# Differential attention: the sums of a head's squares by two fp32r products instead of one in fp32

## What was changed

The head's output is squared twice by ACT, once rounded to fp32r (`sq_hi`) and once whole (into `rt`); DVE subtracts the one from the other (`sq_lo`), and TensorE multiplies both with ones in fp32r, into the same bank. Some calls stand one slot or step later than before, and `ones` is now made by a rounding copy.

```diff
-        ones = ph.sb("ones", [P, P], F32)
+        ones = ph.sb("ones", [P, P], F32R)
+        sq_hi, sq_lo = ([place(f"squares_{n}_{g}", [P, HALF], at + 2 * j, F32R) for g, at in enumerate((0, 28))]
+                        for j, n in enumerate(("hi", "lo")))
...
# ACT, square(h, g)
+                    act.activation(sq_hi[g][:, :], ps[O_BANK[g]][:, :], ACT.Square)
                     act.activation(rt[:, :], ps[O_BANK[g]][:, :], ACT.Square).then_inc(s["o_copied"], 1)
...
# ACT, scores
-                        if slot == 1 and tail:
+                        if slot == 2 and tail:
                             rstd(h - 1, 1)
...
# ACT, values
-                        if n == 12:
+                        if n == 13:
                             rstd(h, 0)
...
# DVE
-                dve.memset(ones[:, :], 1.0)
+                dve.memset(rt[:, 0:P], 1.0).then_inc(s["squares_lo"], 1)
+                dve.wait_ge(s["squares_lo"], 1)
+                dve.tensor_copy(ones[:, :], rt[:, 0:P]).then_inc(s["squares_lo"], 1)
...
+                def squares_lo(h, g):
+                    dve.wait_ge(s["o_copied"], 2 * (2 * h + g) + 3)
+                    dve.tensor_tensor(sq_lo[g][:, :], rt[:, :], sq_hi[g][:, :].bitcast(F32), ALU.subtract)\
+                       .then_inc(s["squares_lo"], 1)
...
# DVE, scores
+                    if tail:
+                        squares_lo(h - 1, 1)
                     for qb in range(8):
...
# DVE, values
-                        if n == 13:
+                        if n == 11:
+                            squares_lo(h, 0)
+                        if n == 14:
                             gated(h, 0)
...
                 heads(dve, scores, values)
+                squares_lo(LAST, 1)
                 gated(LAST, 1)
...
# PE
                 def squares(h, g):
-                    pe.wait_ge(s["o_copied"], 2 * (2 * h + g) + 3)
-                    pe.matmul(ps[SS_BANK[g]][:, :], ones[:, :], rt[:, :], start=True, stop=True)\
+                    pe.wait_ge(s["squares_lo"], 2 * h + g + 3)
+                    pe.matmul(ps[SS_BANK[g]][:, :], ones[:, :], sq_hi[g][:, :], start=True, stop=False)
+                    pe.matmul(ps[SS_BANK[g]][:, :], ones[:, :], sq_lo[g][:, :], start=False, stop=True)\
                       .then_inc(s["ss_done"], 1)
...
# PE, scores
-                        if slot == 0 and tail:
+                        if slot == 1 and tail:
                             squares(h - 1, 1)
...
# PE, values
-                        if n == 11:
+                        if n == 12:
                             squares(h, 0)
...
# PE, behind the last head
                 out_unit(1, 4)
+                out_unit(0, 7)
                 squares(LAST, 1)
-                out_unit(0, 7)
```

More of the change, by code:

```diff
@@ L2692, in differential_attention @@
                  "score0 score1 max0 max1 prob0 prob1 ratios comb scaled pt_turned pt_hi pt_lo pv_done o_copied ss_done ln "
-                 "rstd o_step o_ready o_stored")
+                 "rstd o_step o_ready o_stored squares_lo")
         s = {n: ph.sem(n) for n in names.split()}
```

## The computation

```python
def finish(o, z):
    L = o.shape[1]
    of = o.astype(jnp.float32)
    of = of * lax.rsqrt(jnp.mean(of * of, axis=-1, keepdims=True) + SUBLN_EPS)
    of = of * subln_gain.astype(jnp.float32) * (1.0 - lambda_init)
    return (of.reshape(B, L, D).astype(z.dtype) * jax.nn.silu(z)) @ w_out
```

## Baseline

| | |
|---|---|
| time, median of 3 runs | 2210.36 us (2203.38 to 2211.61) |
| profiled execution: its time / its span | 2207.43 us / 2205.6 us |
| PE matmul busy | 2091.9 us, 95% of the span |
| DVE, ACT, POOL busy | 64%, 47%, 35% |
| L3497, the product with ones, in plain fp32 | 16 calls, 32 records, 594 ns median of one |
| fp32r products of 128x512 in a row (L2571, L2572) | start 0.23 us apart (1525.83, 1526.05) |
| L2944 Square / L3213 subtraction, 128x512 | 0.6 us / 0.69 us |
| L2961 Exp of a score block, 128x1280 | 1330 ns mean, then 0.19 us to read the accumulator |
| L3191 maximum of a score block | 1486 ns mean |
| the head boundary at 1444 us | last v_hi starts at 1445.54, last v_lo ends at 1446.38, first z matmul starts at 1446.53 |

### Its profile

How to read it: one execution, slowest core, us unless ns; L and a number is a source line. 1 busy time by engine, 2 the same in 40 slices (tenths; PEclk the granted TensorE clock), 3 DMA queues, 4 the chain that set the end, 5 groups by cost and what they waited for, 6 DMA issues and landing times. The chain is left out here.

```text
span 2205.6 us, 29336 instructions
## 1 busy us (share of the span) xinstructions
PE 2091.9 (95%) x9996; PEld 1704.4 (77%) x9996; DVE 1405.1 (64%) x1872; ACT 1044.8 (47%) x1677; POOL 770.4 (35%) x505
## 2 busy tenths in 40 slices
PE   6999988889989999999999989999999999999798
PEld 4887777767878888888887868877778787877587
DVE  4545555547478665576445578786768777786863
ACT  4434545445242322332224355666666666665641
POOL 2211232256265455454444542222222232222520
PEclk9999999989999999999999999999999999999899
DMA  3110000023223333336445531101011101112312
GB/s 119 43 39 29 11 29 29 19 79 131 67 91 129 124 114 114 114 100 209 144 145 179 182 138 39 39 29 52 24 43 42 39 29 38 38 36 84 110 69 94
DMA packets 59365, 175.51 MB, mean 80 GB/s; under 512 B 7568, under 2 KB 7984, under 8 KB 59168
## 3 DMA queue, kind: packets, MB, share of 16 engines
q1 hardware_dynamic: 55728, 161.81, 21.3%
q0 software_dynamic: 3568, 12.81, 1.8%
HBM read 144.44 MB, written 29.89 MB: 79 GB/s over the span
## 5 line engine op out<-in xcount | busy, mean ns | idle before, releaser
L2961 ACT ACTIVATE diff_probs<-psum,diff_neg_max 128x1280 f32<-128x1280 f32 x128 | 170.2, 1330 | 122.3 <-DVE diff_neg_max L3191 120.8
L3191 DVE TENSOR_REDUCE diff_neg_max<-psum 128x1 f32<-128x1280 f32 x128 | 189.4, 1486 | 48.6 <-PE psum L2511 48.3
L2570 PE MATMUL psum<-h_hi,w_hi 128*128 128x512 f32 x480 | 193.4, 403 | 7.8 <-DVE h_lo L1531 4.7
L2571 PE MATMUL psum<-h_lo,w_hi 128*128 128x512 f32 x480 | 190.5, 397 | 0.0
L2572 PE MATMUL psum<-h_hi,w_lo 128*128 128x512 f32 x480 | 190.2, 396 | 0.0
L2831 POOL TENSOR_SCALAR diff_probs<-diff_probs,diff_recip 128x1280 f32<-128x1280 f32 x64 | 85.7, 1339 | 268.7 <-DVE diff_probs L3208 268.7
L2239 DVE TENSOR_TENSOR down_a_lo<-down_feat,down_a_hi 128x512 fp32r<-128x512 f32 x42 | 102.8, 2449 | 114.8 <-ACT down_a_hi L2140 113.0
L395 PE MATMUL psum<-h_hi,w_hi 128*128 128x512 f32 x368 | 153.7, 418 | 5.1 <-POOL w_lo L384 2.4
L2510 PE MATMUL psum<-diff_k_hi_lo,diff_q_hi_twice 128*128 128x512 f32 (+1 forms) x384 | 142.3, 371 | 12.0 <-ACT diff_probs L2961 11.3
L1659 POOL TENSOR_TENSOR gu_p_lo<-gu_p_whole,gu_p_hi 128x512 fp32r<-128x512 f32 x84 | 123.2, 1487 | 76.9 <-ACT gu_p_hi L1651 76.9
L396 PE MATMUL psum<-h_lo,w_hi 128*128 128x512 f32 x368 | 146.8, 399 | 0.0
(11 more groups left out here) (454 smaller groups left out, 5677.8 us busy)
## 6 DMA issues: line engine op xcount, KB each, us to landing
down_w_raw<-in_w_down SPq DMA_DIRECT2D x44, 512.0 KB, 3.6
gu_w_next<-in_w_gu SPq DMA_DIRECT2D x42, 512.0 KB, 4.4
w_whole<-in_da_w_in SPq DMA_DIRECT2D x30, 512.0 KB, 3.6
gu_ada_w<-in_ada_w SPq DMA_DIRECT2D x24, 512.0 KB, 3.8
w_whole<-in_w_in SPq DMA_DIRECT2D x23, 512.0 KB, 3.5
kept_hid<-gu_hid SPq DMA_DIRECT2D x44, 256.0 KB, 2.3
down_feat<-kept_hid SPq DMA_DIRECT2D x44, 256.0 KB, 4.2
diff_rope_half<-in_rope SPq DMA_DIRECT2D x17, 512.0 KB, 4.1
```

Source lines behind the costliest of these rows:

```text
L2570: pe.matmul(out, wh, rh, start=(k == 0), stop=False)
L2571: pe.matmul(out, wh, rl, start=False, stop=False)
L2961: act.activation(dst, core.psum[:, 1536 * z:1536 * z + NKEY], ACT.Exp, bias=nm[:, qb % 2, z:z + 1], accum_out=rs[:, qb % 2, z:z + 1]).then ...
L3191: dve.tensor_reduce(nm[:, qb % 2, z:z + 1], core.psum[:, 1536 * z:1536 * z + NKEY], AX.X, ALU.max, negate=True).then_inc(s[f"max{z}"], 1)
```

## A guess before measuring

TensorE was taken to bound the kernel in this part: 24.6 us in six heads, less 3.2 saved in first halves, plus 3 for the last head and later Ln, make +24 us; predicted 2233 us, range 2219 to 2244.

## Measured

New time over old: 1.0163, so slower.

The changed kernel takes 2244.2 us (median of 4 runs, 2243.99 to 2244.82), the kernel before 2206.89 us beside it: ratio 1.0163, 95% interval 1.0145 to 1.0181, or +37 us. The profiled spans are 2242.6 and 2205.6 us, +37.0. The median stands at the very edge of the range forecast (2219 to 2244), 0.2 us past its upper end, and 11 us above the predicted 2233. The rise is +37 us where the forecast sum was +24.

The account below looks back on a forecast made before the run.

Parts of the forecast that it names:

- The main cause: Second z piece's first matmul, slot 2: its wait for the moved Ln grows by 3.2 us per head.
- The chain from rows: Behind slot 2's score: reduction 1.49, Exp with read 1.4, table load 1.28, Ln 0.69, about 4.9 us.
- The step that failed: Six heads: Ln wait 3.2 us, extra Square 0.4 and later product 0.46, together 4.1 us each, 24.6 us.
- the later steps of `values`: First halves: the later Ln, before the tight last steps, adds perhaps 2 us.
- the last head: Last head, without the z wait: adds about 1 us.
- The extra Square ahead of v: Before the first z piece: Square delays the last v_hi 0.4 us; the squares' product comes later, 0.46 us.
- The saving itself: Squares' product: two fp32r products, 0.46 us, replace one of 0.86; 0.40 us saved in 16 calls, 6.4 us.
- Nothing gave a stall back: Rest of each head: no later TensorE wait is large enough to give the stall back.

Follow-up runs that it names:

- the best of the runs: Changed kernel with the Ln back in slot 1, the values calls one step earlier and the Square behind the rounding of v: 2199.7 us, ratio 0.9955.

## Review

### Why the prediction was right on the cause and too low on the size

**The main cause, forecast and shown.** The change moved the Ln of a head's second half from behind the Exp of slot 1 to behind the Exp of slot 2 of the next head's `scores` stage. z piece 6, whose first matmul is in slot 2, shares PSUM bank 7 with the sum of squares and waits for that Ln; the Exp ahead of the Ln needs the score that TensorE makes in the same slot. TensorE's wait for it grew from 0.5 to 3.7 us in each of six heads (3.1 to 22.3 us in all). Putting this one call back brought the kernel from 2244.2 to 2213.48 us; moving it alone in the kernel before made that take 2238.81 instead of 2210.85 us.

**The chain from rows.** The prediction added a reduction of 1.49 us, an Exp with its read of 1.4, a table load of 1.28 and a Ln of 0.69 behind slot 2's score, and found a wait longer by 3.2 us. It is 3.73 instead of 0.52: 3.21 longer. The four terms make 4.86 us, which alone gives 3.0; from the score's end to the waiting matmul it is 5.08 us (1555.49 to 1560.57), the rest being the small gaps between the operations. A chain of known operations behind a known start can be added up like this, with something for the gaps.

**The step that failed: nothing was set down for TensorE's clock.** The prediction's sum was +24 us, the measured rise +37. For the moved Ln it counted only TensorE's wait and nothing for what comes behind it. Behind each 3.7 us wait, in some heads about 1 us later, the granted clock falls to 0.50 (1.2 GHz) for some microseconds, and matmuls start 0.43 us apart instead of 0.23. Putting the Ln back shortened the six heads by 32.06 us while 22.3 us of waits went away: the other 9.8 us, 1.6 in each head, are put down to this. The windows bear it out: 9.4 us at a mean clock of 0.85 (from 1560.6) hold a loss of 1.4 us, and the six heads so reckoned come to 11. Moving the Ln alone in the kernel before cost the six heads 30.56 us, 19.2 of it in waits, so 11.4 beyond them, with the same low clock. Over each of these heads the mean clock is 0.97 or 0.98 in the two kernels with the long wait, and 1.00 in the four kernels without it. That term is most of what the sum lacks; the rest is in the later steps of `values` and in the last head, below. The Trainium skill, "TensorE: Matmul & The Clock Gate", section "Part 1: The HAM clock gate", says that the clock of the array is gated by how busy it has been, and that the gate is either at half or at full. The trace agrees, with 0.50 and 1.00 in its short windows.

**The extra Square ahead of v, forecast and shown.** The prediction put slot 2's score 0.9 us later, since the extra Square delays the last rounding of v (0.4) and the product no longer fills that time (0.46). It starts 8.24 us behind the output copy (1545.91 to 1554.15) instead of 7.39 (1444.57 to 1451.96): 0.85 later. With the Square behind the rounding of v, and the Ln and the steps of `values` back in their old places, the wait of 1.1 us for v was gone and a head was 0.98 us shorter.

**The later steps of `values`, right in kind and too small.** In a head's first half the product, the Ln and Exp and the gating stand one step later. The prediction reckoned this at 2 us in all, against 3.2 us saved in the first halves' products. The stretch from the first to the second output copy became 0.28 us longer in each head (21.11 to 21.39), and 0.66 us shorter than that (20.73) with the calls one step earlier again. So the steps cost 0.66 us a head, 4.6 us in seven, and without them the saving shows as 0.38 us a head, as much as the first half's product became shorter (0.86 to 0.48). In the changed kernel the gating stands directly ahead of a subtraction for which TensorE then waits 0.95 us, near the last steps, where it has no piece of the next head to fill a wait with. That this wait is the gating's, and not that of the other calls moved with it, is read from the trace and was not tested by itself.

**The last head, too small.** It was reckoned at 1 us and is 3.65. With the Ln moved alone it is 1.12 longer than before; putting the Ln back took 0.41 off (95.02 to 94.61), the `values` steps 1.60 (to 93.01), the Square behind v 0.78 (to 92.23). In the best of the runs it is still 0.86 us longer than before. That lies between its two output copies (21.07 us, 20.02 before), where, at the first product with ones, TensorE now waits for the subtraction of the squares, a wait that the kernel before had not (total us, times, longest us, in the fastest run, before the matmul at 2100.75). No run tested it:

```profile
PE psum L3513 <- DVE diff_squares_lo L3224: 1.2, 1, 1.2
```

**The saving itself is real and small, a little smaller than reckoned.** The prediction took 0.40 us in each of 16 calls, 6.4 us. Two fp32r products hold TensorE for 0.48 us instead of 0.86 in a first half and instead of 0.79 in a second, by estimate some 5.5 us in all. With the Ln and the steps of `values` back in their old places and the Square behind v, the six heads were 5.2 us shorter than before (589.76 to 584.58) and the kernel took 2199.7 us, 0.45% less (ratio 0.9938 to 0.9972). Of the 0.86 us per head, 0.38 lie between the first and the second output copy and are the first half's product. The other half microsecond lies behind the second copy, where z piece 6 starts 10.04 us behind it instead of 10.60, in both kernels just behind the Ln: what the second half's product saves is seen there only through a Ln that ends earlier, and how much of it is due to the order of the Square wasn't isolated. That kernel still holds the added work on ScalarE (0.6 us) and VectorE (0.69 us), so in the six heads it is the place of this work that cost, not its amount.

**Nothing gave a stall back, as forecast.** The terms of a head simply add: 98.3 us before, 3.21 of longer wait, 0.85 in front of it, 0.28 in the first-to-second copy stretch and 1.4 to 1.7 of low clock make 104.0 to 104.4 us; the first five heads took 103.95 to 104.31.

### What to carry to other kernels

Where a matmul already waits for an operation of another engine, be it only 0.5 us, that operation's place in its engine's order can be worth more than a cheaper instruction (here 31 us against some 5.5): find what it releases (here a shared PSUM bank), and move it only within the slack that the waits show, never behind something that needs the same slot's matmul. A wait of several microseconds on a busy TensorE can cost more than its length, so read the granted clock behind it; here 3.7 us of wait cost about 5.3. New work on an engine with idle time goes behind the operation that TensorE waits for next, not ahead of it (here 0.98 us in each head).

### What the hardware showed that was not expected

- The granted clock of TensorE fell to 0.50 behind single waits of 3.7 us in an engine otherwise busy, and stayed at 1.00 behind waits of 1.1 us in the same kernel (the window from 1548.3 to 1556.8, just behind such a wait, in head 2). In five heads the time lost to it comes to 1.4 to 1.7 us by the windows; in the sixth head the low clock lasted longer (a window from 1977 to 1987 shows 0.69 on average, 3.1 us lost, where windows behind the first four waits show 0.82 to 0.85 over 9 to 10.5 us), and the head took 105.73 us instead of about 104. Why it lasted longer there is open.
- Each Ln and the Exp behind it cost a table load apiece, 1.28 us each (at 1454.24 and 1456.24 in head 1 of the changed kernel), and so the pair is nearly 4 us on ScalarE. The Trainium skill, "ScalarE: Activation LUTs", section "Table sets: the hidden batching unit", says that one set holds both and that Ln followed by Exp takes one load. Here it takes two, the second of them between the Ln and the Exp; the measurement decides. The load that delays z piece 6 is the first, ahead of the Ln, which that rule would not remove by itself: by an estimate from these rows, the Ln would end 1.28 us earlier without it.
